# A hybrid decoder step on one core: the mixer's projections as pairs of column tiles with seven half products

## The chip, the core and the metric

The kernel runs on one core of a Trainium2 chip. The metric is the device time of one execution in microseconds. A core has a matrix engine (PE, with its weight loads shown as PEld), a vector engine (DVE), a scalar engine (ACT), GpSimd (POOL), and a sync engine (SP) that issues most of the transfers. Each engine works through its own list of instructions in order, and waits on semaphores that other engines raise.

## The reference

One layer of a decoder trunk, for 512 prompt tokens and 32 sample tokens (8 sequences of 4), 544 tokens in all, all in float32. Cut to what matters here:

```python
h = rmsnorm(x, g_mix)
proj = h @ w_in                       # 1024 -> 9216 columns
q, fg, inp, og, cb, cc, ch, ga, gb = split(proj)
o, s_new = hgrn2_scan(silu(q), kf(fg), inp, logf(fg), s_hg)     # 8 heads of 128 x 128
o = rmsnorm(o, g_hg_out) * silu(og)
y_a = o @ w_br_a                      # 1024 x 1024
conv = causal_conv3(cc * ch)          # per channel
y_b = (cb * conv) @ w_br_b            # 1024 x 1024
x = x + (sigmoid(ga) * y_a + sigmoid(gb) * y_b) @ w_out
x = x + hier_moe(rmsnorm(x, g_ffn))   # 32 experts, 2 per token
x = x + sigmoid(rmsnorm(x, g_ple) @ w_ple_gate) * (p @ w_ple_proj)
return rmsnorm(x, g_final)
```

## The kernel before

`schedule()` writes one list of events, and every engine walks it in the same order and issues its own part of each event. The first part of the program, up to `w_out`, is called the mixer here; behind it follow the routing, the experts and the last projection.

Ten projections are made in column tiles: `fg`, `q`, `cc`, `ch`, `cb`, `og`, `gb`, `ga` (from `w_in`), `yb` and `ya` (from `w_br_b` and `w_br_a`), eight tiles each, 80 in all. A tile has 128 output columns on the partitions and the 544 tokens beside them, in two halves of 272. PE makes it with 16 matmul instructions (8 blocks of the inner 1024 times 2 halves of the tokens, line 971), each of which the profile records as two matmuls; it fills two banks of PSUM. `v` is made the other way round, with the tokens on the partitions (lines 981 and 984). Weights come in chunks of 512 columns (2 MB) into two halves of the buffer `weights`. ACT or DVE takes a tile out of PSUM; ACT's copy for `fg` and `cc`, and a product with something on DVE for the rest.

`front(g)` stands for the four tiles each of `fg` and `q` and for `v` of one group of four heads. `attention(g)` is its scan, in steps. There are seven levels of a binary split. `lev` of a level makes decayed queries and keys with four two-input instructions on DVE (lines 787 to 793), two exponentials on ACT and a memset on POOL (line 536); `sc` multiplies them on PE (lines 1006 and 1009) and DVE copies the results into the attention matrix (lines 802 and 807). Queries and keys of a level have one buffer, so that `lev` of the next level waits until PE has made the last `sc` of this one, and the next `sc` waits for that `lev`. Then come `diag` (line 1015) and, for each head, `stA` (its key-value products, line 1030, from which DVE makes the state, lines 829 to 837) and `stB` (outputs and new sample states, lines 1042 to 1055, and DVE's lines 846 and 850). The sample state of a head is loaded once DVE is through with the head before.

`weave` lays projection tiles between these steps: 24 tiles of `cc`, `ch` and `cb` in the first group's scan, and `gb`, `yb` and `og` in the second's. For a tile of `ch` DVE multiplies, ACT makes five copies, and DVE convolves (lines 859 to 872). The rest of the tiles follow behind the second scan, with the per-head norms (`sq`, `stat`, `norm`) between them.

Of the kernel before, what the change touches and what calls it, by code (L numbers as in the profile page):

```python
# [19 lines left out]
I32 = mybir.dt.int32  # L20
U32 = mybir.dt.uint32
U8 = mybir.dt.uint8
ALU = mybir.AluOpType
# [35 lines left out]
def schedule():  # L59

    ev = [("xT", t) for t in range(NT)]

    def tiles(kind, g):
        return [(kind, j) for j in (range(NT) if kind == "v" else range(4 * g, 4 * g + 4))]
# [14 lines left out]
    def weave(steps, fill, levels):  # L79
# [3 lines left out]
        size = [1.0 if kind in COL or kind in ("yb", "ya") else 0.15 for kind, _ in fill]  # L83
        for i, s in enumerate(steps):
            out += s
            done += share[i] / sum(share) * sum(size)
            while n < len(fill) and sum(size[:n + 1]) <= done + 0.01:
# [20 lines left out]
TILE_KINDS = {"xT", "fg", "q", "v", "cc", "ch", "cb", "stat", "og", "gb", "yb", "ga", "ya"}  # L108
# [13 lines left out]
def layer(nc, a, o):  # L122
# [4 lines left out]
    chunks, chunk_of, last_tile = [], {}, {}  # L127
    tile_no, n = {}, 0
    for kind, x in ev:
        if kind not in TILE_KINDS:  # L130
            continue
        tile_no[kind, x] = n
        if kind not in ("xT", "stat"):
            g = x[0] if kind == "v" else x // 4
# [1724 lines left out]
```

## Time and profile before

| | us |
|---|---|
| median of 3 runs | 1317.22 (1316.95 to 1317.22) |
| the profiled execution | 1319.14, of which its span 1317.4 |
| PE busy in the span | 1226.1 (93%) |
| DVE, ACT, POOL busy | 477.9, 236.4, 89.7 |
| the mixer, from the first projection matmul to the first of `w_out` | 21.7 to 835.7 |

The page divides the span among the engines. Busy time of one engine says nothing on what it does in a given stretch, so the stretches are read apart: the scan of the first group lies between 114.7 and 361 us, that of the second between 455 and 660 us. In the views by time each row is a run of like instructions: start in us, how long they took together, engine, line, operation, output and inputs, shapes, count, and in brackets the engine's idle time before it with what ended it. A matmul instruction on float32 counts as two.

### The profile page before, as it was taken

How to read it: one execution, taken by the hardware profiler on the slowest of the kernel's cores; microseconds unless marked ns; L12 is line 12 of the kernel's file. 1: busy time of each engine (PE TensorE's matmuls, PEld its weight loads, DVE VectorE, ACT ScalarE, POOL GpSimd, SP SyncE). 2: the span in 40 equal slices, each digit the busy share in tenths (PEclk: the TensorE clock that was granted, in tenths of full speed). 3: DMA queues.
4: the chain of work that ended last, by engine and by line, in shares of the span. 5: the costliest groups of instructions: out<-in, count | busy, mean ns of one | idle time of the engine just before them, and what ended most of it. 6: DMA issues, size and time to landing. Idle time of an engine off the chain costs nothing. (4 is left out here: it accounts for less than half of the span.)

```text
span 1317.4 us, 14719 instructions
## 1 busy us (share of the span) xinstructions
PE 1226.1 (93%) x5983; PEld 860.5 (65%) x5983; DVE 477.9 (36%) x980; ACT 236.4 (18%) x414; POOL 89.7 (7%) x99
## 2 busy tenths in 40 slices
PE   5999999999999999999999999988699977888796
PEld 4668888877775888878777788544555534444342
DVE  3234375134214365424312211155433322322464
ACT  3232121010004221101212000011022221211222
POOL 0000000000000000000000000001212212121000
PEclk9999999998999999989899999999599998899998
DMA  6111110233122201221354414301489999998300
GB/s 239 64 64 64 64 65 0 80 100 102 47 84 88 86 1 64 81 88 47 98 169 164 175 64 160 128 32 67 159 330 379 376 383 393 386 391 331 139 33 36
DMA packets 76348, 191.77 MB, mean 146 GB/s; under 512 B 8774, under 2 KB 27030, under 8 KB 68088
## 3 DMA queue, kind: packets, MB, share of 16 engines
q1 hardware_dynamic: 70580, 181.72, 37.8%
q0 software_dynamic: 5440, 8.94, 2.1%
q8 instruction: 48, 0.79, 0.2%
q10 hardware_dynamic: 260, 0.16, 0.0%
q14 instruction: 20, 0.16, 0.0%
HBM read 180.68 MB, written 17.98 MB: 151 GB/s over the span
## 5 line engine op out<-in xcount | busy, mean ns | idle before, releaser
L971 PE MATMUL ps<-arena,weights 128*128 128x272 f32 x2560 | 613.0, 401 | 5.1 <-ACT arena L650 2.5
L971 PEld LDWEIGHTS ps<-arena,weights 128*128 128x128 f32 x2560 | 494.4, 194 | 119.0 <-issue 11.4
L1459 PE MATMUL ps<-arena 128*64 128x256 f32 x832 | 110.5, 425 | 21.8 <-DMA arena<-in_w_up 21.8
L1459 PEld LDWEIGHTS ps<-arena 128*64 128x64 f32 x832 | 64.2, 153 | 59.0 <-DMA arena<-in_w_up 23.5
L681 DVE TENSOR_SCALAR arena<-arena 128x544 f32<-128x544 f32 x32 | 14.2, 444 | 203.7 <-ACT arena L579 112.0
L1138 PE MATMUL ps<-weights,arena 128*128 128x512 f32 (+1 forms) x160 | 68.2, 629 | 2.1 <-PEq L437 2.1
L1546 DVE TENSOR_SCALAR arena<-arena 64x256 f32<-64x256 f32 x32 | 9.1, 285 | 157.1 <-ACT arena L1510 157.1
L1717 PE MATMUL ps<-arena 128*128 128x512 f32 (+1 forms) x160 | 63.0, 594 | 1.4 <-DVE arena L1786 1.4
L984 PE MATMUL ps<-weights,arena 128*128 128x512 f32 x128 | 55.3, 592 | 0.0
L1006 PE MATMUL ps<-arena 128*128 128x64 f32 x448 | 54.2, 275 | 0.6 <-DVE arena L793 0.6
L1006 PEld LDWEIGHTS ps<-arena 128*128 128x128 f32 x448 | 53.0, 192 | 2.4 <-DVE arena L793 1.1
L1138 PEld LDWEIGHTS ps<-weights,arena 128*128 128x128 f32 (+1 forms) x160 | 27.6, 186 | 38.3 <-issue 38.2
L1472 PE MATMUL ps<-arena 128*64 128x512 f32 x208 | 50.3, 604 | 0.6 <-DVE arena L1571 0.6
L1717 PEld LDWEIGHTS ps<-arena 128*128 128x128 f32 (+1 forms) x160 | 25.8, 174 | 36.3 <-issue 36.3
L536 POOL MEMSET arena<- 128x1024 f32 (+1 forms) x14 | 13.9, 991 | 512.7 <-PE ps L998 354.1
L984 PEld LDWEIGHTS ps<-weights,arena 128*128 128x128 f32 x128 | 24.3, 190 | 29.8 <-issue 29.7
L1419 POOL DMA_INDIRECT expert_rows<-arena x32 | 29.3, 916 | 197.9 <-DVE arena L1561 192.0
L1510 ACT ACTIVATE arena<-ps 64x256 f32<-64x256 f32 x32 | 12.1, 378 | 158.5 <-PE ps L1459 137.7
L802 DVE COPY_PREDICATED arena<-level_masks,ps 128x256 f32<-128x256 uint8 x56 | 28.2, 519 | 25.3 <-PE ps L1006 20.8
L1447 PEld LDWEIGHTS ps<-ident,arena 64*128 64x128 f32 (+1 forms) x256 | 21.4, 143 | 23.1 <-issue 10.8
L1447 PE MATMUL ps<-ident,arena 64*128 64x64 f32 (+1 forms) x256 | 29.9, 248 | 7.0 <-DMA arena<-h_rows,arena 5.8
L659 ACT ACTIVATE arena<-ps 128x544 f32<-128x544 f32 x16 | 10.0, 624 | 135.5 <-PE ps L971 135.5
(234 smaller groups left out, 1074.4 us busy)
## 6 DMA issues: line engine op xcount, KB each, us to landing
weights<-in_w_in SPq DMA_DIRECT2D x18, 2048.0 KB, 8.2
arena<-in_w_gate SPq DMA_DIRECT2D x26, 1024.0 KB
arena<-in_w_up SPq DMA_DIRECT2D x26, 1024.0 KB
arena<-in_w_down SPq DMA_DIRECT2D x26, 1024.0 KB
weights<-in_w_gate SPq DMA_DIRECT2D x6, 1024.0 KB
weights<-in_w_up SPq DMA_DIRECT2D x6, 1024.0 KB
weights<-in_w_down SPq DMA_DIRECT2D x6, 1024.0 KB
arena<-in_x_prompt SPq DMA_DIRECT2D x8, 512.0 KB, 8.3
```

Of the source, the lines that this page charges most:

```text
L536: nc.gpsimd.memset(v, 0.0).then_inc(kl_zeroed, 1)
L681: return v.tensor_scalar(x, x, 0.5, 0.5, ALU.mult, ALU.add)
L802: ins = v.copy_predicated(dst, lmask[:, l, :].rearrange("p (b i) -> p b i", i=hs), ps[:, b, 0:256].rearrange("p (b i) -> p b i", i=hs))
L971: ins = mm(ps[:, b + s, 0:HF], W[:, c % 2, k, col:col + P], src[:, k, s * HF:s * HF + HF], start=(k == 0), stop=(k == KT - 1))
L984: ins = mm(ps[0:TOK[t], b, :], hT[:, k, tok(t)], W[:, c % 2, k, :], start=(k == 0), stop=(k == KT - 1))
L1006: ins = mm(ps[:, b, 64 * c:64 * c + 64], Kl[:, h, c * P:c * P + P], Ql[:, h, 64 * c:64 * c + 64], start=True, stop=True)
L1138: ins = mm(ps[at_half(t, s), b + s, :], m[:, k, tok(t)], W[:, (c0 + s) % 2, k, :], start=(k == 0), stop=(k == KT - 1))
L1419: nc.gpsimd.indirect_dma_start(out=y_dram, out_offset=bass.IndirectOffsetOnAxis(ap=tb[0:CAP, e, 1:2], axis=0), in_=yo[s][0:CAP], in_offset ...
L1447: ins = tr(ps[:, k // 4, (k % 4) * P:(k % 4) * P + r], xg[s][0:r, k * P:k * P + P], ident[0:r, 0:r])
L1459: ins = mm(ps[u * UP:u * UP + CAP, 2 + s, 0:DE], xgT[s][:, k, :], w[e % 5][:, k, :], start=(k == 0), stop=(k == KT - 1))
L1472: ins = mm(ps[c * UP:c * UP + CAP, 4 + c, :], hidT[s][:, k, :], wdn[e % 5][:, k, 512 * c:512 * c + 512], start=(k == 0), stop=(k == 1))
L1717: ins = mm(ps[at_half(t, c), b + c, :], h3T[t % 2][:, k, 0:n], wpg[c][:, k, :], start=(k == 0), stop=(k == KT - 1))
```

## The change

Two column tiles are now made together, as the pairs of an output block of 256 columns by 544 tokens. The block is split in two by its columns, by the tokens and by the inner dimension, and made from seven products of a quarter's size instead of eight: `P1` to `P7`, each of 4 matmul instructions of 272 columns in one bank of PSUM. So a pair takes 28 instructions on PE (line 1055) in place of 32. Four of the products need sums of weight quarters, which GpSimd makes for the next pair while PE works on this one (`weight_sums`, 4 instructions of 128 x 512 a pair, 40 pairs), and four need sums of token quarters, which DVE makes once for each of the three inputs (`T`, 4 instructions of 128 x 1088). ACT copies `P1` and `P5` out (`take_parts`), and DVE adds up the quarters in seven instructions of 128 x 272 a pair (`add_up`). What DVE did to a tile straight from PSUM it does now from SBUF behind that, tile by tile. Weight chunks have 256 columns (1 MB) and three buffers, `v` is made in two halves of 256 columns, and the bookkeeping of PSUM goes by bank.

The list of events is another one too: each group's scan has six pairs between its steps (`cc`, `ch`, `cb`, twice), `gb` and the norms follow behind the second scan, then `og`, `ga`, `yb` and `ya`. The loads of the tokens for the residual stand at `ya`, those of four of the five first experts behind the mixer.

```diff
+        return [(kind, 2 * g), (kind, 2 * g + 1)]
 
     def front(g):
         v = [("v", (g, t)) for t in range(NT)]
-        return [*tiles("fg", g), ("gates", g), *v[0:2], ("gexp", g), ("kprep", g), *v[2:], *tiles("q", g), ("qprep", g)]
+        return [*pairs("fg", g), ("gates", g), *v[0:2], ("gexp", g), ("kprep", g), *v[2:], *pairs("q", g), ("qprep", g)]
...
-    ev += front(0)
-    ev += weave(attention(0), [x for g in range(2) for k in ("cc", "ch", "cb") for x in tiles(k, g)], 1.5)
-    ev += [("cvout", 0)]
-    ev += front(1)
-    yb = tiles("yb", 1)
-    ev += weave(attention(1), tiles("gb", 0) + tiles("yb", 0) + tiles("gb", 1) +
-                [yb[0], ("sq", 0), yb[1], ("sq", 1), yb[2], ("stat", 0), ("stat", 1), ("sq", 2), ("norm", 1), ("sq", 3),
-                 yb[3], ("stat", 2), ("stat", 3), ("norm", 3)] + tiles("og", 0), 1.0)
-    for j in (4, 6):
-        ev += [("sq", j), ("sq", j + 1), ("ga", j - 4), ("stat", j), ("stat", j + 1), ("ga", j - 3), ("norm", j + 1)]
-    ev += tiles("og", 1)
-    ev += [("pT", t) for t in range(NT)]
-    ev += tiles("ya", 0) + tiles("ga", 1) + tiles("ya", 1)
+    for g in range(2):
+        ev += front(g)
+        ev += weave(attention(g), [(k, 2 * g + p) for p in range(2) for k in ("cc", "ch", "cb")], 1.5)
+    ev += [("cvout", 0), ("T", 1)]
+    for p in range(4):
+        ev += [("sq", 2 * p), ("sq", 2 * p + 1), ("gb", p), ("stat", 2 * p), ("stat", 2 * p + 1), ("norm", 2 * p + 1)]
+    ev += pairs("og", 0) + pairs("og", 1) + pairs("ga", 0) + pairs("ga", 1) + [("T", 2)] + pairs("yb", 0) + pairs("yb", 1)
+    ev += [("ya", 0)] + [("pT", t) for t in range(NT)] + [("ya", 1), ("ya", 2), ("ya", 3)]
...
+PRODUCTS = ("P1", "P2", "P6", "P5", "P3", "P7", "P4")
...
+        if kind in PAIR_KINDS:
+            for i, role in enumerate(PRODUCTS):
+                use((role, kind, x), (first + i) % 4)
+            first += 7
...
+                    if c >= 3:
+                        kind, x, _ = chunks[c - 3]
+                        full(sp, (kind, x) if kind == "v" else ("P4", kind, x))
+                    sp.dma_start(Wc[buf_of[c]], chunks[c][2].rearrange("(k p) n -> p k n", p=P)).then_inc(w_loaded[buf_of[c]], 16)
...
+                def weight_sums(n):
+                    kind, p = pair_order[n]
+                    w = Wc[buf_of[chunk_of[kind, p][0]]]
+                    A11, A12, A21, A22 = (w[:, 4 * c:4 * c + 4, P * r:P * r + P] for r in range(2) for c in range(2))
+                    w_ready(pool, kind, p)
+                    for i, (role, x, y, op) in enumerate((("P5", A21, A22, ALU.add), ("P6", SW[:, 0], A11, ALU.subtract),
+                                                          ("P3", A12, SW[:, 1], ALU.subtract), ("P7", A11, A21, ALU.subtract))):
+                        if n:
+                            full(pool, (role, *pair_order[n - 1]))
+                        if 1 <= i <= 2:
+                            pool.wait_ge(s_ready, 4 * n + i)
+                        nc.gpsimd.tensor_tensor(SW[:, i], x, y, op).then_inc(s_ready, 1)
+
+                weight_sums(0)
                 for kind, x in ev:
+                    if kind in PAIR_KINDS and pair_no[kind, x] + 1 < len(pair_order):
+                        weight_sums(pair_no[kind, x] + 1)
...
+                def take_parts(kind, p):
+                    n = pair_no[kind, p]
+                    for i, role in enumerate(("P1", "P5")):
+                        b, freed = full(act, (role, kind, p))
+                        if n and role == "P1":
+                            taken(act, ("P2", *pair_order[n - 1])), taken(act, ("P6", *pair_order[n - 1]))
+                        elif n:
+                            act.wait_ge(quad_done, n)
+                        nc.scalar.activation(E[:, i, :], ps[:, b, 0:HF], ACT.Copy).then_inc(freed, 1)
...
+                def add_up(kind, p, d0, d1, ask=False):
+
+                    lo0, hi0, lo1, hi1 = d0[:, 0:HF], d0[:, HF:T], d1[:, 0:HF], d1[:, HF:T]
+                    b, freed = full(dve, ("P2", kind, p))
+                    taken(dve, ("P1", kind, p))
+                    v.tensor_tensor(lo0, ps[:, b, 0:HF], E[:, 0, :], ALU.add).then_inc(freed, 1)
+                    b, freed = full(dve, ("P6", kind, p))
+                    v.tensor_tensor(hi1, ps[:, b, 0:HF], E[:, 0, :], ALU.add).then_inc(freed, 1)
+                    taken(dve, ("P6", kind, p)), taken(dve, ("P5", kind, p))
+                    link(v.tensor_tensor(hi0, hi1, E[:, 1, :], ALU.add))
+                    b, freed = full(dve, ("P3", kind, p))
+                    v.tensor_tensor(hi0, ps[:, b, 0:HF], hi0, ALU.add).then_inc(freed, 1)
+                    if ask:
+                        tile_done(dve, kind, 2 * p)
+                        v.engine_nop().then_inc(d2a, 1)
+                    b, freed = full(dve, ("P7", kind, p))
+                    v.tensor_tensor(lo1, ps[:, b, 0:HF], hi1, ALU.add).then_inc(freed, 1)
+                    taken(dve, ("P7", kind, p))
+                    v.tensor_tensor(hi1, lo1, E[:, 1, :], ALU.add).then_inc(quad_done, 1)
+                    b, freed = full(dve, ("P4", kind, p))
+                    dve.wait_ge(quad_done, pair_no[kind, p] + 1)
+                    v.tensor_tensor(lo1, ps[:, b, 0:HF], lo1, ALU.add).then_inc(freed, 1)
+                    if ask:
+                        tile_done(dve, kind, 2 * p + 1)
+                        v.engine_nop().then_inc(d2a, 1)
+                    else:
+                        tile_done(dve, kind, 2 * p), tile_done(dve, kind, 2 * p + 1)
...
+                        b11, b12, b21, b22 = (src[:, 4 * c:4 * c + 4, HF * r:HF * r + HF] for c in range(2) for r in range(2))
+                        for i, (dst, p0, p1) in enumerate(((0, b12, b11), (1, b22, t4[:, 0]), (2, b21, t4[:, 1]), (3, b22, b12))):
+                            if 1 <= i <= 2:
+                                dve.wait_ge(t_ready, 4 * x + i)
+                            v.tensor_tensor(t4[:, dst], p0, p1, ALU.subtract).then_inc(t_ready, 1)
...
+                        add_up(kind, x, tmp[:, 0, :], tmp[:, 1, :])
+                        for j in (2 * x, 2 * x + 1):
+                            u = U[:, j % 2, :]
+                            us = u[:, 2 + TP:UW].rearrange("p (b t) -> p b t", b=NB)
+                            link(v.tensor_tensor(C[:, j, :], C[:, j, :], tmp[:, j % 2, :], ALU.mult))
+                            link(v.memset(u[:, 0:2], 0.0))
+                            v.engine_nop().then_inc(d2a, 1)
+                            for _ in range(5):
+                                from_act()
...
+                        for role, w4, x4, sums, t_need in (("P1", A11, B11, 0, 0), ("P2", A12, B21, 0, 0), ("P6", SW[:, 1], t4[:, 1], 2, 2),
+                                                           ("P5", SW[:, 0], t4[:, 0], 1, 1), ("P3", SW[:, 2], B22, 3, 0),
+                                                           ("P7", SW[:, 3], t4[:, 3], 4, 4), ("P4", A22, t4[:, 2], 0, 3)):
+                            b = empty((role, kind, x))
+                            if sums:
+                                pe.wait_ge(s_ready, 4 * n + sums)
+                            if t_need and n == 0:
+                                pe.wait_ge(t_ready, t_need)
+                            for k in range(4):
+                                ins = mm(ps[:, b, 0:HF], w4[:, k, :], x4[:, k, :], start=(k == 0), stop=(k == 3))
+                            ins.then_inc(bank_ready[b], 1)
```

How this moves instructions shows in three places. On PE, from the transposes of the keys (line 994 before, 1078 now) into the levels of the first scan; `x16` of line 971 is one tile, `x28` of line 1055 one pair. Before:

```order
L994 MATMUL ps<-ident,arena 128x128 x16
L998 MATMUL ps<-ident,arena 32x128 x4
L971 MATMUL ps<-arena,weights 128x272 x16
L1006 MATMUL ps<-arena 128x64 x16
L971 MATMUL ps<-arena,weights 128x272 x32
L1006 MATMUL ps<-arena 128x64 x16
L971 MATMUL ps<-arena,weights 128x272 x32
L1006 MATMUL ps<-arena 128x64 x16
```

And now, for the same steps and the two that follow (lines 1090 and 1093 are `sc`, 16 instructions of 128x64 to a level):

```order
L1078 MATMUL ps<-ident,arena 128x128 x16
L1082 MATMUL ps<-ident,arena 32x128 x4
L1090 MATMUL ps<-arena 128x64 x32
L1055 MATMUL ps<-arena,weights 128x272 x28
L1090 MATMUL ps<-arena 128x64 x32
L1055 MATMUL ps<-arena,weights 128x272 x28
L1090 MATMUL ps<-arena 128x64 x20
L1093 MATMUL ps<-arena 32x16
```

Before, each level's `sc` had one or two tiles in front of it; now two levels in a row stand together, then a pair.

On DVE, in the same scan, between the levels, around a tile of `ch`. Before, from the end of one `lev` over a tile's convolution to the copies of `sc`:

```order
L793 TENSOR_TENSOR arena<-arena 128x4x32x8
L859 TENSOR_TENSOR arena<-arena,ps 128x544
L861 MEMSET arena 128x2
L862 ISA
L868 TENSOR_SCALAR arena<-arena,gain_cols 128x512
L869 TENSOR_SCALAR arena<-arena,gain_cols 128x32
L871 SCALAR_TENSOR_TENSOR arena<-arena,gain_cols 128x512
L872 SCALAR_TENSOR_TENSOR arena<-arena,gain_cols 128x32
L871 SCALAR_TENSOR_TENSOR arena<-arena,gain_cols 128x512
L872 SCALAR_TENSOR_TENSOR arena<-arena,gain_cols 128x32
L802 COPY_PREDICATED arena<-level_masks,ps 128x32x8 x4
```

Now, the second of the pair's two convolutions (the first stands just ahead of it, with the same lines) and what follows it:

```order
L942 TENSOR_TENSOR arena<-arena 128x544
L943 MEMSET arena 128x2
L944 ISA
L950 TENSOR_SCALAR arena<-arena,gain_cols 128x512
L951 TENSOR_SCALAR arena<-arena,gain_cols 128x32
L953 SCALAR_TENSOR_TENSOR arena<-arena,gain_cols 128x512
L954 SCALAR_TENSOR_TENSOR arena<-arena,gain_cols 128x32
L953 SCALAR_TENSOR_TENSOR arena<-arena,gain_cols 128x512
L954 SCALAR_TENSOR_TENSOR arena<-arena,gain_cols 128x32
L884 COPY_PREDICATED arena<-level_masks,ps 128x64x4 x4
L869 TENSOR_TENSOR arena<-arena 128x1088
```

Both convolutions of a pair stand ahead of the copies of the next `sc` (line 884) and of the `lev` behind it (line 869 on), where one stood before.

On POOL, from the first memsets into the first scan. Before:

```order
L523 MEMSET arena 128x160x2
L536 MEMSET arena 128x4x4x64
L536 MEMSET arena 128x4x8x32
L536 MEMSET arena 128x4x16x16
L536 MEMSET arena 128x4x32x8
```

And now:

```order
L539 MEMSET arena 128x160x2
L552 ISA
L552 TENSOR_TENSOR weights<-weights 128x512 x20
L569 MEMSET arena 128x4x4x64
L569 MEMSET arena 128x4x8x32
L569 MEMSET arena 128x4x16x16
L552 TENSOR_TENSOR weights<-weights 128x512 x4
L569 MEMSET arena 128x4x32x8
```

The weight sums of a pair stand at the event of the pair before it, so those of `ch` stand between the memsets of the third and the fourth level.

## Rows read from the trace of the kernel before

**Rows 1.** The page, part 1: busy us, share of the span, instructions

```profile
PE 1226.1 (93%) x5983; PEld 860.5 (65%) x5983; DVE 477.9 (36%) x980; ACT 236.4 (18%) x414; POOL 89.7 (7%) x99
```

**Rows 2.** Stretches: us, busy PE, PEld, DVE, ACT, POOL; granted clock; DMA share, GB/s

```profile
114.70:361.00 246.30, 245.20 (x1226) 203.62 (x1224) 106.95 (x174) 32.27 (x71) 6.93 (x7) 0.96 0.21 68
```

**Rows 3.** Groups by line and form: count | busy us, mean ns | idle before, by releaser

```profile
L971 PE MATMUL ps<-arena,weights 128*128 128x272 f32 x2560 | 613.0, 401 | 5.1 <-ACT arena L650 2.5 <-DVE arena L754 1.6 <-DVE arena L717 1.0
...
L536 POOL MEMSET arena<- 128x1024 f32 x10 | 9.5, 953 | 456.4 <-PE ps L998 354.1 <-PE ps L1006 102.2
...
L750 DVE TENSOR_TENSOR arena<-arena,ps 128x544 f32<-128x544 f32 x8 | 5.8, 722 | 0.3
```

**Rows 4.** PE by time: the first four tiles of fg

```profile
21.72 29.57 PE L971 MATMUL ps<-arena,weights 128*128 128x272 f32 x128 [0.98 <-DVE arena L717]
```

**Rows 5.** PE by time: into the second scan, and a wait in the first

```profile
170.19 3.79 PE L1006 MATMUL ps<-arena 128*128 128x64 f32 x32 [0.63 <-DVE arena L793]
...
452.26 1.91 PE L994 MATMUL ps<-ident,arena 128*128 128x128 f32 x16
...
455.24 7.50 PE L971 MATMUL ps<-arena,weights 128*128 128x272 f32 x32
462.57 3.68 PE L1006 MATMUL ps<-arena 128*128 128x64 f32 x32
466.09 7.55 PE L971 MATMUL ps<-arena,weights 128*128 128x272 f32 x32
```

**Rows 6.** DVE by time: the same levels of the second scan

```profile
460.48 1.22 DVE L793 TENSOR_TENSOR arena<-arena 128x1024 f32<-128x1024 f32 x1
...
466.29 0.45 DVE L802 COPY_PREDICATED arena<-level_masks,ps 128x256 f32<-128x256 uint8 x1 [0.45 <-PE ps L1006]
...
470.45 1.22 DVE L793 TENSOR_TENSOR arena<-arena 128x1024 f32<-128x1024 f32 x1
```

**Rows 7.** DVE by time: a tile of ch, and a level of 1088 columns

```profile
170.05 0.71 DVE L859 TENSOR_TENSOR arena<-arena,ps 128x544 f32<-128x544 f32 x1
...
174.83 0.25 DVE L872 SCALAR_TENSOR_TENSOR arena<-arena,gain_cols 128x32 f32<-128x32 f32 x1
...
193.86 1.42 DVE L802 COPY_PREDICATED arena<-level_masks,ps 128x256 f32<-128x256 uint8 x4
...
199.35 1.29 DVE L793 TENSOR_TENSOR arena<-arena 128x1088 f32<-128x1088 f32 x1
```

**Rows 8.** PE and DVE by time: the first head of the first scan

```profile
258.87 1.05 PE L1030 MATMUL ps<-arena 128*128 128x128 f32 x8
...
267.10 0.61 PE L1042 MATMUL ps<-arena 128*128 128x128 f32 x4
...
270.96 1.98 PE L1055 MATMUL ps<-arena 32*128 32x512 f32 x4
...
261.32 1.21 DVE L837 TENSOR_TENSOR arena<-arena,small_consts 32x1024 f32<-32x1024 f32 x1
...
272.33 1.34 DVE L850 TENSOR_TENSOR arena<-arena,ps 128x512 f32<-128x512 f32 x2
```

**Rows 9.** Transfers issued from 298 to 300 us: KB, us from issue to landing

```profile
arena<-in_state_hgrn SPq DMA_DIRECT2D x1, 512.0 KB, 5.0
```

**Rows 10.** PE by time: the experts, before and behind waits for weights

```profile
1061.64 5.30 PE L1459 MATMUL ps<-arena 128*64 128x256 f32 x32 [4.04 <-DMA arena<-in_w_up]
...
1079.80 3.67 PE L1459 MATMUL ps<-arena 128*64 128x256 f32 x32 [2.30 <-DMA arena<-in_w_up]
...
1089.69 6.62 PE L1459 MATMUL ps<-arena 128*64 128x256 f32 x32 [3.05 <-DMA arena<-in_w_up]
```

**Rows 11.** Stretches of the experts and the routing, columns as in rows 2

```profile
934.00:940.00 6.00, 5.75 (x32) 4.52 (x30) 3.43 (x21) 0.68 (x3) 0.92 (x1) 0.50 0.07 22
1062.00:1064.00 2.00, 2.00 (x12) 1.12 (x10) 0.00 (x0) 0.00 (x0) 0.00 (x0) 0.50 1.00 414
```

**Rows 12.** PE by time: narrow matmuls of the routing at either clock

```profile
881.26 1.98 PE L1157 MATMUL ps<-arena 128*128 128x36 f32 x16 [1.11 <-ACT arena L1225]
...
922.95 3.63 PE L1157 MATMUL ps<-arena 128*128 128x36 f32 x16 [4.26 <-ACT arena L1225]
```

**Rows 13.** PE by time: a tile of ga behind the norms of two heads

```profile
685.60 14.93 PE L971 MATMUL ps<-arena,weights 128*128 128x272 f32 x64 [1.16 <-ACT arena L650]
```

More of the change, by code:

```diff
@@ L156, in use @@
         used[b] += 1
+    first = 0
+    for kind, x in ev:
+        if kind in PAIR_KINDS:
+            for i, role in enumerate(PRODUCTS):
+                use((role, kind, x), (first + i) % 4)
+            first += 7
+        elif kind in ("xT", "stat"):
+            for s in range(2):
+                use((kind, x, s), (first + s) % 4)
+            first += 2
+        elif kind == "v":
+            use((kind, x), first % 4)
+            first += 1
     for kind, x in ev:
@@ L366, in full, with taken, tile_done, w_ready @@
             return b, bank_freed[b]
+        def taken(eng, key):
+            b, i = bank_use[key]
+            eng.wait_ge(bank_freed[b], i + 1)
+        def tile_done(eng, kind, x):
+            p = x // 2
+            if x % 2 == 0:
+                taken(eng, ("P2", kind, p)), taken(eng, ("P3", kind, p))
+            else:
+                taken(eng, ("P4", kind, p))
+                eng.wait_ge(quad_done, pair_no[kind, p] + 1)
+        def w_ready(eng, kind, x):
+            for c in chunk_of[kind, x]:
+                eng.wait_ge(w_loaded[buf_of[c]], 16 * (nth_in_buf[c] + 1))
         def after_banks(eng, keys):
@@ L966, in _ @@
-                        pe.wait_ge(w_loaded[c % 2], 16 * (c // 2 + 1))
-                        src = {"yb": C, "ya": oT}.get(kind, hT)
-                        col = (x % 4) * P
-                        for k in range(KT):
-                            for s in range(2):
-                                ins = mm(ps[:, b + s, 0:HF], W[:, c % 2, k, col:col + P], src[:, k, s * HF:s * HF + HF],
-                                         start=(k == 0), stop=(k == KT - 1))
-                        ins.then_inc(tile_ready[n % 2], 1)
+                                taken(pe, ("xT", t, 0)), taken(pe, ("xT", t, 1))
@@ new lines, in _ @@
+                        s = {"yb": 1, "ya": 2}.get(kind, 0)
+                        if x == 0 and s:
+                            pe.wait_ge(t_ready, 4 * s + 4)
+                        n, src, t4 = pair_no[kind, x], (hT, C, oT)[s], TT[s]
+                        w = Wc[buf_of[chunk_of[kind, x][0]]]
+                        w_ready(pe, kind, x)
+                        A11, A12, A21, A22 = (w[:, 4 * c:4 * c + 4, P * r:P * r + P] for r in range(2) for c in range(2))
+                        B11, B12, B21, B22 = (src[:, 4 * c:4 * c + 4, HF * r:HF * r + HF] for c in range(2) for r in range(2))
@@ L986, in _ @@
-                        ins.then_inc(tile_ready[n % 2], 1)
+                        w_ready(pe, kind, x)
+                        wv = [Wc[buf_of[c]] for c in chunk_of[kind, x]]
+                        b = empty((kind, x))
+                        if TOK[t] <= UP:
+                            for k in range(KT):
+                                for u in range(2):
+                                    ins = mm(ps[u * UP:u * UP + TOK[t], b, 0:256], hT[:, k, tok(t)], wv[u][:, k, :], start=(k == 0),
+                                             stop=(k == KT - 1))
+                        else:
+                            for u in range(2):
+                                for k in range(KT):
+                                    ins = mm(ps[0:TOK[t], b, 256 * u:256 * u + 256], hT[:, k, tok(t)], wv[u][:, k, :], start=(k == 0),
+                                             stop=(k == KT - 1))
```

396 lines of the change are left out of this document (182 added, 214 removed).

## The prediction

> **What bounds the kernel now.** I read the engines' shares first [rows 1]: PE is busy for 93% of the span and DVE for 36%, so by the average PE is all that counts. An average hides what matters for this change, so next came the stretches [rows 2]: in the first scan PE is busy for 245.2 of 246.3 us, although DVE works on 107 us of chains that PE has to wait for. The groups by line [rows 3] show that the tiles' matmuls are half of all of PE's busy time (613.0 us) with 5.1 us idle before them. Last came PE's and DVE's rows by time in a scan [rows 5, 6]: a level's `sc` (3.7 us) alternates with a tile of 7.4 us, and DVE's chain for the next level runs beside the tile. So the mixer is bound by PE, but only because tiles lie over the scan's chains. What the change removes from PE counts in full where PE has other work, and what it takes away as cover costs in full.
>
> **Products.** Four tiles take 29.57 us [rows 4]: 0.231 us a matmul as recorded. A pair goes from 64 to 56 of these, from 14.8 to 12.9 us; 40 pairs save 40 x 8 x 0.231 = 73.9 us. This is at full clock; the clock comes as a term of its own.
>
> **Adds on DVE, copies on ACT.** Seven adds of 128x272 a pair. 128x544 from PSUM took 0.72 us [rows 3]; half the columns lie between 0.36 and 0.72, and I take 0.45, as most of the time goes by columns. That is 3.2 us in a pair's 12.9, and six of the seven lie beside products still to come. What is exposed is the last: 0.5 us behind the pair. Cover: the next matmuls, or where none follow it is counted below.
>
> **Weight sums on GpSimd.** No row shows POOL reading two operands. From below: half of a memset of 1024 columns (0.953 us [rows 3]), 0.48 us. From above: three streams in place of one, 1.4 us, and a two-input DVE instruction of 1.29 us [rows 7] in the way, 2.7 us. A pair leaves 12.9 / 4 = 3.2 us for each sum, and the first is needed by the third product of the next pair; so at both ends the sums are hidden and I take 1.4 us. The rule of the Trainium skill that speaks against this is in "GPSIMD Engine Reference", section "Performance versus the Vector engine": two-input arithmetic belongs on VectorE, GpSimd needs about twice its time. It gives 4497 ns for 2048 columns; an estimate from that is 1.1 us for 512, and 4.5 us a pair. No run here shows it yet; by it, as by the bounds from the rows, the sum stays as it is.
>
> **Cover taken from the scans.** This decides. In a group's scan there stood 24 and 18 tiles; now 6 pairs in each. Where two steps of the scan stand together on PE, it waits. At full clock, for one scan:
> - keys to the first level: from the first transpose to the end of `lev` 9.4 us (452.26 to 461.70 [rows 5, 6]), 0.45 more for the added instruction ahead of it; PE's own transposes take 3.0. Idle 6.9.
> - two further levels without a pair (the second and the fourth): from the end of `sc` (466.25) to that of `lev` (471.67), 5.4, plus the signal: 5.5 each [rows 5, 6], 11.0.
> - the level behind the pair of `ch`: a tile's convolution holds DVE for 5.03 us (170.05 to 175.08 [rows 7]), and two of them with the last add stand ahead of `sc`'s copies and the wide `lev` (6.8 us, 193.86 to 200.64). 0.5 + 10.1 + 6.8 = 17.4, less `sc`'s 3.7: 13.7.
> - the level after it, wide and uncovered: 0.45 + 0.2 + 5.36 = 6.0.
> - heads [rows 8]: `stA` to `stB` without a pair, 261.32 + 1.21 - 259.92 = 2.6, twice, 5.2; the state's adds behind `stB`, 273.67 - 272.94 = 0.7, twice, 1.5. Behind the second pair of `ch`: 0.5 + 10.1 + 1.2 + 1.3 = 13.1 less `stB`'s 5.8: 7.3. The load of a head's state takes 5.0 us to land [rows 9], about as long as `stA` and the head's first products then take: 0.8 for two heads.
>
> Sum 6.9 + 11.0 + 13.7 + 6.0 + 5.2 + 1.5 + 7.3 + 0.8 = 52.4 us; for two scans 104.8.
>
> **Small terms.** The norms of two heads let PE wait 1.16 us twice [rows 13]; now four times and behind more DVE work, some 1.7 each: 4 us more. The sums of tokens (12 x 1.3 us on DVE) lie beside products that don't need them. The last pair has four DVE instructions of 0.72 behind it, before two: 1.4. In all 6 us.
>
> **The clock.** Before, the tiles' 613.0 us hold 613.0 - 2560 x 0.231 = 21.6 us lost to a low clock. Waits bring such losses: after 3.05 and 4.04 us of idle 32 matmuls took 6.62 and 5.30 us, after 2.30 us 3.67 [rows 10]; the granted clock was then 0.50, 1.2 GHz [rows 11]. In a scan six waits are of 5.5 us or more. From below: six times 1.6 = 10 us a scan. From above: narrow matmuls leave the clock where it is (5.75 us busy of 6.00, and 0.50 throughout [rows 11]) and take nearly twice as long (3.63 against 1.98 us [rows 12]). Then `sc` behind a wait doubles: 3 x 3.5 + 2 x 4.7 = 19.9; the key products of three heads 2.7, two heads' `stB` 9.0; and five pairs start at half clock, 2.3 each (mean of 1.6 and 3.0), 11.5. Together 43 us. I take 34, nearer the row of narrow matmuls, without the two `stB`, which lie partly beside the state's load. For two scans 68, less the 21.6 that go: +46; ends -2 and +64.
>
> **The sum.** -73.9 + 104.8 + 6 + 46.4 = +83.3 us. The profiled execution took 1319.14 us, 1.7 outside its span of 1317.4; it becomes 1400.7 + 1.7 = 1402.4. It is 1.9 above the median of the runs, so 1400.5 for the median: **1400 us**. Routing and experts move by nothing: five experts are still loaded before the first is used, later than before but in a stretch with idle DMA.
>
> **Rivals.**
> *The clock hardly falls.* `sc` or the first matmuls of a pair restore it at once. For: in the first scan the mean clock was 0.96 with all those narrow `sc` [rows 2]. Against: rows 11. Time: 1317.2 + 36.9 - 2 = 1352 to about 1375.
> *The scan's chains cost little, and the change is faster.* The place is the levels: one wait in the first scan lasted only 0.63 us, behind a single tile and with a convolution on DVE [rows 5]. If the four waits of levels other than the one behind `ch` came to 0.63 each, a scan's idle is 52.4 - 23.9 + 2.5 = 31 us; with three falls of the clock of 1.6 us each the sum is -73.9 + 62 + 6 + 10 - 22 = -18: 1299 us. It decides from idle and clock together under 45 us a scan. Against: the 0.63 is what 7.55 us of tile left over of 8.2.
> *GpSimd is the bound.* If a sum takes 4.0 us (1.4 and two instructions of 1.29 on DVE ahead of it), a pair takes 16.0 and the 28 pairs outside the scans lose 3.1 each: 87 us, 1487. "SBUF — State Buffer" of the Trainium skill, section "Who interferes with whom", says that a VectorE instruction with two SBUF inputs and a GpSimd instruction that reads SBUF keep each other out; no run here shows it. Against: only two of the seven adds have both inputs in SBUF.
>
> **Chances.** The forecast's case 0.74 (1375 to 1425 us), the clock's rival 0.11, GpSimd 0.06, the faster case 0.06, of which 0.01 ends within 0.2% (2.6 us, about what can be told from no change), slower for a cause not named 0.03. Faster 0.05, same 0.01, slower 0.94. The range 1352 to 1432 reaches from the clock's lower end past its upper (1418) with 14 us for clashes of DVE and POOL that no row prices; it holds 0.85.
>
> **What would show it.** Line 1055 with 2240 matmuls of at least 517 us. PE's idle before line 1090 about 75 us in both scans together, released by DVE's line 875, with one wait near 14 us behind each first pair of `ch`; before lines 1114 and 1126 some 30. A granted clock of about 0.75 in the scans and 1.00 in `og` to `ya`. POOL's line 552 160 times at 1.1 to 2.7 us, and no wait of PE for it. It would be wrong if the scans show PE idle for under 45 us each with the clock, or if PE waits for POOL.

## The result, and the profile after

| | before | after |
|---|---|---|
| time, median of the runs | 1317.09 us | 1427.18 us (1422.81 to 1430.02) |
| ratio | | 1.0837, 95% interval 1.0806 to 1.0867 |
| span of the profiled execution | 1317.4 us | 1428.3 us |
| TensorE busy / idle in it | 1226.1 / 91.3 us | 1218.1 / 210.2 us |

The forecast was 1400 us in a range of 1352 to 1432: sign, mechanism and range hold, and the size is 27 us short. The page after, part 1 (columns as in [rows 1]):

```profile
PE 1218.1 (85%) x5791; PEld 881.3 (62%) x5791; DVE 648.4 (45%) x1277; ACT 259.7 (18%) x486; POOL 303.7 (21%) x259
```

These shares already hold the account. Idle time of PE grew by 210.2 - 91.3 = 118.9 us. Its busy time fell by only 8.0, though the work fell by the 73.9 us of the saved products: the other 65.9 are the same work at a lower granted clock. 118.9 - 8.0 = 110.9 us is the difference of the spans.

The two scans, as stretches (columns as in [rows 2]):

```profile
111.70:346.00 234.30, 179.46 (x803) 150.32 (x802) 114.53 (x180) 30.12 (x60) 36.40 (x30) 0.72 0.15 46
431.00:664.00 233.00, 176.98 (x814) 149.03 (x812) 116.14 (x184) 30.14 (x60) 39.32 (x32) 0.73 0.20 61
```

Where PE was busy for all but 1.1 us at a granted clock of 0.96 [rows 2], it now stands idle for 55 us of each scan, and the mean clock is 0.72. The groups by line (columns as in [rows 3]):

```profile
L1055 PE MATMUL ps<-arena,weights 128*128 128x272 f32 x2240 | 539.9, 404 | 6.0 <-ACT arena L686 5.3 <-DVE arena L783 0.7
...
L552 POOL TENSOR_TENSOR weights<-weights 128x512 f32<-128x512 f32 x160 | 214.2, 1349 | 559.9 <-PE ps L1055 503.2 <-DMA weights<-in_w_in 45.4
L1090 PE MATMUL ps<-arena 128*128 128x64 f32 x448 | 88.8, 381 | 76.4 <-DVE arena L875 76.4
...
L743 DVE TENSOR_TENSOR arena<-arena 128x272 f32<-128x272 f32 x40 | 44.4, 1110 | 71.1 <-ACT arena L608 71.1
L750 DVE TENSOR_TENSOR arena<-ps,arena 128x272 f32<-128x272 f32 x40 | 17.7, 442 | 52.9 <-PE ps L1055 52.9
L752 DVE TENSOR_TENSOR arena<-arena 128x272 f32<-128x272 f32 x40 | 17.7, 442 | 1.4
```

The pairs' matmuls fell from 613.0 us [rows 3] to 539.9. The levels' products (line 1090) wait 76.4 us for DVE's line 875, the last operation of a level. Lines 743 and 752 are the same addition in the same shape and take 1.11 and 0.44 us; an experiment below says why.

PE by time in the first scan shows idle and clock together; the rows that answer to [rows 5]:

```profile
122.07 7.09 PE L1090 MATMUL ps<-arena 128*128 128x64 f32 x32 [6.86 <-DVE arena L875]
134.63 7.09 PE L1090 MATMUL ps<-arena 128*128 128x64 f32 x32 [5.47 <-DVE arena L875]
141.52 15.50 PE L1055 MATMUL ps<-arena,weights 128*128 128x272 f32 x56
156.85 3.68 PE L1090 MATMUL ps<-arena 128*128 128x64 f32 x32
165.99 7.09 PE L1090 MATMUL ps<-arena 128*128 128x64 f32 x32 [5.46 <-DVE arena L875]
...
205.65 1.97 PE L1090 MATMUL ps<-arena 128*128 128x64 f32 x8 [14.08 <-DVE arena L875]
...
275.32 1.19 PE L1126 MATMUL ps<-arena 128*128 128x128 f32 x4 [2.80 <-issue]
...
279.13 3.58 PE L1134 MATMUL ps<-arena 128*128 128x4 f32 x16
...
317.55 2.08 PE L1114 MATMUL ps<-arena 128*128 128x128 f32 x8 [7.74 <-DVE arena L932]
```

Behind every wait of 5 us or more a level's 32 products take 7.09 us in place of 3.68 (in the two wide levels 8 take 1.97 in place of 1.10), and a pair behind them starts at half clock too (15.50 us against 13.0). Only behind a pair do the products take 3.68. That this is the clock, the stretches show (columns as in [rows 2]): a level behind a wait, and the end of the pair that follows.

```profile
122.10:129.10 7.00, 7.00 (x32) 6.87 (x32) 1.33 (x3) 0.00 (x0) 0.00 (x0) 0.50 0.01 2
149.00:156.80 7.80, 7.80 (x35) 6.47 (x35) 2.94 (x5) 0.40 (x1) 4.85 (x4) 1.00 0.01 2
```

A granted clock of 0.50 is 1.2 GHz, 1.00 is 2.4 GHz.

One place was not in the forecast: the start. DVE and POOL by time after, then PE:

```profile
15.54 1.23 DVE L407 TENSOR_SCALAR sum_sq<-sum_sq 128x3 f32<-128x3 f32 x1
...
17.00 1.11 DVE L413 TENSOR_TENSOR newton<-rstd 128x3 f32<-128x3 f32 x1
...
13.70 5.61 POOL L552 TENSOR_TENSOR weights<-weights 128x512 f32<-128x512 f32 x4 [9.96 <-DMA weights<-in_w_in]
...
22.07 4.67 PE L1032 MATMUL ps<-ident,arena 128*128 128x128 f32 x24 [4.33 <-ACT arena L599]
27.42 27.37 PE L1055 MATMUL ps<-arena,weights 128*128 128x272 f32 x112 [0.69 <-DVE arena L783]
```

DVE works out the tokens' scales on three columns; while POOL makes the first weight sums, these tiny operations take 1.1 to 1.2 us. PE waits 4.33 us for the tokens that ACT scales by them, and the first pair starts at 27.42 us, where the first tile started at 21.72 [rows 4].

### The profile page after: what moved, and what is told of

It is laid out like the page before. It is cut to its first block and busy times, and to the rows that moved or that the text cites. A ratio compares the mean times of both kernels' runs of the same rounds, so it can differ in the third digit from the quotient of the medians.

```text
span 1428.3 us, 15395 instructions
## 1 busy us (share of the span) xinstructions
PE 1218.1 (85%) x5791; PEld 881.3 (62%) x5791; DVE 648.4 (45%) x1277; ACT 259.7 (18%) x486; POOL 303.7 (21%) x259
## 5 line engine op out<-in xcount | busy, mean ns | idle before, releaser
L1055 PE MATMUL ps<-arena,weights 128*128 128x272 f32 x2240 | 539.9, 404 | 6.0 <-ACT arena L686 5.3
L1055 PEld LDWEIGHTS ps<-arena,weights 128*128 128x128 f32 x2240 | 439.1, 197 | 104.9 <-issue 10.8
L552 POOL TENSOR_TENSOR weights<-weights 128x512 f32<-128x512 f32 x160 | 214.2, 1349 | 559.9 <-PE ps L1055 503.2
L1090 PE MATMUL ps<-arena 128*128 128x64 f32 x448 | 88.8, 381 | 76.4 <-DVE arena L875 76.4
L1090 PEld LDWEIGHTS ps<-arena 128*128 128x128 f32 x448 | 84.8, 291 | 78.9 <-DVE arena L875 78.1
L1545 PE MATMUL ps<-arena 128*64 128x256 f32 x832 | 107.8, 418 | 24.5 <-DMA arena<-in_w_up 24.5
L608 ACT ACTIVATE arena<-ps 128x272 f32<-128x272 f32 x80 | 31.6, 396 | 377.0 <-PE ps L1055 377.0
L743 DVE TENSOR_TENSOR arena<-arena 128x272 f32<-128x272 f32 x40 | 44.4, 1110 | 71.1 <-ACT arena L608 71.1
L1070 PE MATMUL ps<-weights,arena 128*128 128x256 f32 x256 | 55.6, 379 | 0.0
L1070 PEld LDWEIGHTS ps<-weights,arena 128*128 128x128 f32 x256 | 48.6, 190 | 6.7
L739 DVE TENSOR_TENSOR arena<-ps,arena 128x272 f32<-128x272 f32 x40 | 17.6, 440 | 68.4 <-PE ps L1055 68.1
L750 DVE TENSOR_TENSOR arena<-ps,arena 128x272 f32<-128x272 f32 x40 | 17.7, 442 | 52.9 <-PE ps L1055 52.9
```

The source lines that it names most:

```text
L552: nc.gpsimd.tensor_tensor(SW[:, i], x, y, op).then_inc(s_ready, 1)
L608: nc.scalar.activation(E[:, i, :], ps[:, b, 0:HF], ACT.Copy).then_inc(freed, 1)
L743: link(v.tensor_tensor(hi0, hi1, E[:, 1, :], ALU.add))
L1055: ins = mm(ps[:, b, 0:HF], w4[:, k, :], x4[:, k, :], start=(k == 0), stop=(k == 3))
L1070: ins = mm(ps[0:TOK[t], b, 256 * u:256 * u + 256], hT[:, k, tok(t)], wv[u][:, k, :], start=(k == 0), stop=(k == KT - 1))
L1090: ins = mm(ps[:, b, 64 * c:64 * c + 64], Kl[:, h, c * P:c * P + P], Ql[:, h, 64 * c:64 * c + 64], start=True, stop=True)
```

## The experiments

Theory: the change takes cover from the scans, and waits and the half clock they bring cost more than the products save. Rivals: the seven-product pair is dear in itself (adds on DVE, sums on POOL); DVE's work bounds the scans wherever it stands; GpSimd holds DVE up throughout. Each time is a median; each ratio is against runs of the kernel before on the same chip, whose medians lay between 1317.0 and 1319.8 us, so that times from different chips can be compared to some 3 us.

**Pairs in two pieces.** The same arithmetic in another order: four products of a pair, then three, each piece behind a step of the scan.

```diff
-        share = [levels if i <= LEV + 1 else 1.0 for i in range(len(steps))]
+        fill = [e for pair in fill for e in (pair, ("rest", pair))]
+        at = [*range(LEV), LEV + 1, LEV + 2, LEV + 4, LEV + 6, LEV + 8]
...
+                out.append(fill[at.index(i)])
```

> Each pair that lies over a scan is issued in two pieces, four products and then three, one piece behind each of the first seven level steps, one behind the causal blocks and one before each stB; no arithmetic changes. Cover theory (waits that lost their fill, and the half clock that they bring, are what the change costs): the two bare level waits of 5.5 us and the 6.9 us one behind the keys go, the waits behind the two convolutions stay at some 7 us each, idle per scan falls from 53 to about 25 us and most of the 43 us per scan at half clock with it: about 1325 us (1300 to 1370). Rival (the seven-product pair is dear in itself, by its adds on VectorE and its sums on GpSimd): the same sums and adds are still there, 1410 to 1435 us.

Measured 1325.61 us, ratio 1.0061 (1.0032 to 1.0089). 102 us came back with every sum and add in place. The page's part 1:

```profile
PE 1183.7 (89%) x5791; PEld 853.1 (64%) x5791; DVE 665.5 (50%) x1277; ACT 259.1 (20%) x486; POOL 321.2 (24%) x259
```

PE's idle time fell from 210.2 to 1323.5 - 1183.7 = 139.8 us, its busy time by 34 us. This rules out that the sums and adds of the pairs are what costs the 110 us.

**The convolution later.** Pairs whole; the taps of a `ch` tile stand behind the next level's work on DVE.

```diff
+    def late(ev):
...
+                return late(ev[:a + 1] + [("taps", 2 * x)] + ev[a + 1:b + 1] + [("taps", 2 * x + 1)] + ev[b + 1:])
```

> Pairs stay whole; only the three-tap convolution of each ch tile is put behind the next level step's VectorE work (or the next stA's) instead of ahead of it. Cover theory: the waits of 14.1 and 7.7 us per scan fall to about 6 and 2, 27 us in two scans, with 10 to 20 us less at half clock: 1380 to 1400 us. Rival (VectorE's work is the bound of the scans, wherever it stands): what one wait loses the next gains, 1420 to 1430 us.

Measured 1394.27 us, ratio 1.0582 (1.0551 to 1.0614). The longest wait of the levels is now 6.9 us, that of the keys, and PE's idle time fell by 31.8 us (210.2 to 1392.6 - 1214.2 = 178.4). Its busy time fell by only 3.9 us, where 10 to 20 at half clock were expected to go.

```profile
PE 1214.2 (87%) x5791; PEld 877.7 (63%) x5791; DVE 648.0 (47%) x1277; ACT 259.2 (19%) x486; POOL 304.0 (22%) x259
```

What cost was the place of DVE's work in the order: its amount is the same.

**Both.**

> Both edits together. Cover theory: idle per scan about 12 us, little half clock: 1285 us (1255 to 1330), so below the kernel before, since the products' saving of 74 us is no longer spent. Rival (seven-product pairs cost by adds and sums): not under 1400 us.

Measured 1303.55 us, ratio 0.9887 (0.9861 to 0.9914): 1.1% less than before, though 18 us over the 1285 expected. PE by time:

```profile
113.35 7.50 PE L1093 MATMUL ps<-arena,weights 128*128 128x272 f32 x32
120.69 3.68 PE L1128 MATMUL ps<-arena 128*128 128x64 f32 x32
124.21 5.72 PE L1093 MATMUL ps<-arena,weights 128*128 128x272 f32 x24
133.00 7.09 PE L1128 MATMUL ps<-arena 128*128 128x64 f32 x32 [3.07 <-DVE arena L902]
```

Behind four products nothing waits here. Behind three (5.72 us) PE waits 3.07 us more, though a bare wait was only 5.46: DVE's work for a level had become longer. The cause shows when the products are dealt out singly, below.

**No weight sums.** The 160 operations on POOL are left out, and the products that read them read plain quarters (so the projections' values are not the reference's).

```diff
-                weight_sums(0)
...
-                        for role, w4, x4, sums, t_need in (("P1", A11, B11, 0, 0), ("P2", A12, B21, 0, 0), ("P6", SW[:, 1], t4[:, 1], 2, 2),
...
+                        for role, w4, x4, sums, t_need in (("P1", A11, B11, 0, 0), ("P2", A12, B21, 0, 0), ("P6", A11, t4[:, 1], 0, 2),
...
```

> GpSimd's 160 weight sums are left out; the products that read them read plain quarters of the weights (so the projections' values are not the reference's), all else stands. Cover theory: GpSimd is hidden but for the start, where VectorE's small operations and the first pair gain 5 to 6 us, and VectorE's two-input add gains 0.6 us in each of 40 pairs, nearly all of it hidden: 1410 to 1422 us. GpSimd theory (the sums hold VectorE up all through the scans): 1370 us or less.

Measured 1415.59 us, ratio 1.0746 (1.0707 to 1.0785): 11.6 us less than after. In its groups the levels' waits have not moved, and the addition that took 1.11 us takes 0.44:

```profile
L1074 PE MATMUL ps<-arena 128*128 128x64 f32 x448 | 88.8, 381 | 76.4 <-DVE arena L859 76.4
...
L727 DVE TENSOR_TENSOR arena<-arena 128x272 f32<-128x272 f32 x40 | 17.7, 442 | 71.1 <-ACT arena L592 71.1
```

So the sums do hold DVE up, 26.7 us in that line alone, but in this order not where PE waits for it.

**The first sums later.** POOL waits with its first four sums until DVE has the scales.

```diff
+                            v.engine_nop().then_inc(scales_ready, 1)
...
+                pool.wait_ge(scales_ready, 1)
                 weight_sums(0)
```

> The changed kernel, but GpSimd's first four weight sums wait until VectorE has the tokens' scales (a matter of 3 us). Contention theory: VectorE's scales take 0.16 us an operation again, the first pair starts near 22 us instead of 27.4, and the sums, done by about 22 us, still come ahead of the first product that reads them: 1421 to 1424 us. Rival (the start is late for another reason, or the first pair waits for its sums instead): 1426 to 1430 us.

Measured 1415.72 us, ratio 1.0727 (1.0695 to 1.0759), 11.5 us less than after where 3 to 6 were expected, and all that leaving every sum out gives. DVE and PE by time:

```profile
14.61 0.16 DVE L408 TENSOR_SCALAR sum_sq<-sum_sq 128x3 f32<-128x3 f32 x1
...
22.43 25.91 PE L1058 MATMUL ps<-arena,weights 128*128 128x272 f32 x112 [1.47 <-DVE arena L786]
```

The start is 5.0 us earlier, and the first pairs take 25.91 us where 27.37 stood: after, the first six of their matmuls had taken 3.06 us, 0.51 each in place of 0.23, which is about the pace of half clock. The other 5 us lie in the first scan and the projections behind it (319.5 us from the first keys to the second after, 314.0 here); no wait is shorter there, so it is the clock, and why it stood higher stays open. In both kernels the same products behind the same wait came at either clock: in the changed one line 1134 of the second head took 3.58 us in the first scan and 1.95 in the second.

**Waits filled.** Matmuls of no use ahead of what waits; the waits themselves stay.

```diff
+                FILL = {("sc", 0): 20, ("sc", 1): 16, ("sc", 3): 16, ("sc", 5): 44, ("sc", 6): 18, ("stB", 1): 8, ("stB", 3): 8, ("stA", 3): 22}
...
+                    for _ in range(n):
+                        mm(ps[:, bank, 0:HF], ident[:, :], hT[:, 0, 0:HF], start=True, stop=True)
```

> The changed kernel with matmuls of no use (identity by tokens, 128x272, into the bank that the next pair will take) in the bare waits of each scan: 20 ahead of level 0's products, 16 ahead of levels 1 and 3, 44 behind the first ch pair, 18 ahead of level 6, 8 ahead of two stB, 22 ahead of the last stA; each block is sized at some two thirds of its wait at full clock, so no wait ends later. The waits are as long as before. Clock theory (half of the loss is the half clock that follows a wait): the level products fall from 7.1 to 3.7 us, 43 us per scan at half clock become 10 or less: 1345 to 1375 us. Rival (the waits alone cost, the clock follows something else): 1415 to 1430 us.

Measured 1405.32 us, ratio 1.0655 (1.063 to 1.068), which settles nothing: a matmul instruction counts as two in the profile, and I had sized the blocks by one. They took 152.8 us where some 105 were to fill. Again at the right size:

> As the run with filled waits, with blocks of the right size: in its trace a 128x272 matmul shows as two passes of 0.233 us, so its blocks were twice as long as meant (152.8 us in all for some 105 of waits) and the waits ended later by that. Now 14, 11, 11, 29, 12, 5, 5 and 15 matmuls of 0.47 us, each block just shorter than its wait; the waits stay. Clock theory: level products 3.7 us throughout and 43 us per scan at half clock down to 10 or so: 1345 to 1375 us. Rival (time is lost by the waits alone): 1415 us or more.

Measured 1369.87 us, ratio 1.041 (1.0375 to 1.0445), as the clock theory has it. PE by time:

```profile
113.08 6.58 PE L1028 MATMUL ps<-arena,ident 128*128 128x272 f32 x28
120.11 3.79 PE L1101 MATMUL ps<-arena 128*128 128x64 f32 x32 [0.44 <-DVE arena L875]
123.73 5.26 PE L1028 MATMUL ps<-arena,ident 128*128 128x272 f32 x22
129.37 3.79 PE L1101 MATMUL ps<-arena 128*128 128x64 f32 x32 [0.38 <-DVE arena L875]
132.99 13.05 PE L1066 MATMUL ps<-arena,weights 128*128 128x272 f32 x56
```

The blocks' group, and the page's part 1:

```profile
L1028 PE MATMUL ps<-arena,ident 128*128 128x272 f32 x408 | 107.8, 426 | 0.0
...
PE 1255.2 (92%) x6199; PEld 907.3 (66%) x6199; DVE 646.8 (47%) x1277; ACT 260.3 (19%) x486; POOL 304.1 (22%) x259
```

With 107.8 us of useless work in place of 100.3 us of idle time (210.2 to 1365.1 - 1255.2 = 109.9), 57 us came back. That prices the half clock by itself. Without the blocks PE was busy for 1255.2 - 107.8 = 1147.4 us, 70.7 less than after.

**The kernel before with less fill.** Eight products, single tiles, but 12 of `cc`, `ch`, `cb` in each scan.

```diff
-    ev += weave(attention(0), [x for g in range(2) for k in ("cc", "ch", "cb") for x in tiles(k, g)], 1.5)
+    ev += weave(attention(0), [x for k in ("cc", "ch", "cb") for x in tiles(k, 0)], 1.5)
...
+    ev += weave(attention(1), [x for k in ("cc", "ch", "cb") for x in tiles(k, 1)], 1.5)
```

> The kernel before, eight-product tiles and all, with only the fill of the changed kernel over its scans: 12 tiles of cc, ch, cb per scan (88.7 us of matmuls), and the gb, yb and og tiles behind the second scan; tiles stay singles of 7.4 us. Cover theory: two bare waits per scan (6.9 and 5.5 us) and one behind a ch tile, some 22 us idle and 15 at half clock per scan: 1317 + 65, about 1380 us (1350 to 1400), though no seven-product pair is in it. Rival (the pairs themselves are what costs): 1310 to 1335 us.

Measured 1393.29 us, ratio 1.0572 (1.0538 to 1.0607). PE by time:

```profile
123.49 7.09 PE L1005 MATMUL ps<-arena 128*128 128x64 f32 x32 [6.35 <-DVE arena L794]
130.37 9.83 PE L972 MATMUL ps<-arena,weights 128*128 128x272 f32 x32
140.04 3.68 PE L1005 MATMUL ps<-arena 128*128 128x64 f32 x32
...
197.69 1.97 PE L1005 MATMUL ps<-arena 128*128 128x64 f32 x8 [9.27 <-DVE arena L794]
...
PE 1253.7 (90%) x5983; PEld 884.4 (63%) x5983; DVE 477.7 (34%) x980; ACT 236.4 (17%) x414; POOL 89.5 (6%) x99
```

76 us are lost without a seven-product pair anywhere: idle 91.3 to 139.7, busy 27.6 more for the same work (last row: the page's part 1). The first scan, from its keys to the end of its last head, lasts 189.5 us here with 11 tiles inside (81 us) and 221.8 after with five pairs inside (64 us). Singles of 7.4 us cover five of the seven levels and lumps of 12.9 cover two; and one convolution stands ahead of a level here, two after (waits of 9.27 and 14.08 us). How much of the difference is due to which, no run separates.

**Products dealt out singly.** Four products to each level wait, across the borders of pairs, the taps late and the first sums late.

```diff
+SIZES = [4] * 9 + [3] * 2
...
+        todo = [(k, p, role) for k, p in fill for role in PRODUCTS]
+        sizes = dict(zip([*range(LEV), LEV + 2, LEV + 4, LEV + 6, LEV + 8], SIZES))
...
+                out.append(("piece", tuple(todo[:sizes[i]])))
```

> Products of the pairs over a scan are dealt out singly, four to each of the seven level waits (7.4 us each) and 4, 4, 3, 3 ahead of the stB, across the borders of pairs; the convolution stands behind the next level step, and the first weight sums wait for the scales. Cover theory: of the 13 us idle per scan that are left with pieces of four and three, 3 x 1.7 go, 5 us of half clock with them, and 5 at the start: 1283 us (1270 to 1295). Rival (with the waits covered VectorE's work is the bound of the scans): 1300 us, no better than pieces of four and three.

Measured 1290.23 us, ratio 0.9775 (0.9754 to 0.9797): 13 us better and inside the range, but not for its reason: the first scan lasts 171.9 us, with pieces of four and three 172.6. Of the 11.5 us between the two profiled executions 4.7 lie at the start, 3 in the rest of the mixer, and 3.6 from `w_out` on, which this edit does not touch. DVE in two levels, then POOL:

```profile
147.02 1.23 DVE L924 TENSOR_TENSOR arena<-arena 128x1024 f32<-128x1024 f32 x1 [0.23 <-DVE arena L939]
148.17 2.30 DVE L926 TENSOR_TENSOR arena<-arena 128x1024 f32<-128x1024 f32 x1
150.39 2.30 DVE L928 TENSOR_TENSOR arena<-arena 128x1024 f32<-128x1024 f32 x1
...
163.53 1.22 DVE L926 TENSOR_TENSOR arena<-arena 128x1024 f32<-128x1024 f32 x1
...
147.29 8.73 POOL L575 TENSOR_TENSOR weights<-weights 128x512 f32<-128x512 f32 x4
```

In the level where POOL's sums run the operations take 2.30 us, in the next 1.22. With a pair dealt out over several levels its sums had come to stand in one of them; in the changed kernel they ran behind the level's operations (line 875 took 1.24 us in the mean). It also fits the 3.07 us in the run with both edits, where the last three operations of a level took 1.70 us in the mean.

**The sums behind the levels.** The same, and over a scan POOL's sums wait until DVE has the level in hand ready.

```diff
+                    levels += kind == "lev"
+                    if kind == "piece" and done:
+                        pool.wait_ge(lev_ready, 2 * levels)
```

> The kernel that deals the products out singly, and GpSimd's weight sums over a scan wait until VectorE has the level in hand ready. In the trace without that wait the level's three last operations take 2.3 us each where the sums run and 1.22 where they don't, in three or four levels per scan, 3.3 us a level. Contention theory: all levels at 1.22 us, the waits under four products (7.5 us) gone, the clock nearly full over the scans (of 172 us per scan 10 idle and 24 lost at half clock): 1240 us (1225 to 1265). Rival (the scans' dips of the clock have another cause, such as the 64-column products): 1280 to 1292 us.

Measured 1272.83 us, ratio 0.9657 (0.9625 to 0.9688): 17 us less: 8 us above the range of the theory and 7 below that of its rival, so neither holds in full. PE, POOL and the page's part 1:

```profile
119.57 7.55 PE L1093 MATMUL ps<-arena,weights 128*128 128x272 f32 x32
126.96 3.68 PE L1152 MATMUL ps<-arena 128*128 128x64 f32 x32
...
189.81 1.67 PE L1152 MATMUL ps<-arena 128*128 128x64 f32 x8 [2.04 <-DVE arena L934]
...
125.24 5.35 POOL L575 TENSOR_TENSOR weights<-weights 128x512 f32<-128x512 f32 x4 [4.49 <-DVE arena L934]
...
PE 1160.1 (91%) x5791; PEld 834.8 (66%) x5791; DVE 650.1 (51%) x1277; ACT 258.7 (20%) x486; POOL 305.3 (24%) x259
```

Four sums take 5.35 us in place of 8.73, the level operations of 1024 columns are all back at 1.22 us in the mean, the first four levels follow each other without a wait, and the first scan lasts 162 us. That is the theory's mechanism; what it had too high is the clock that this gives back. Against the kernel before, PE is busy for 66.0 us less and idle for 19.6 more: 46 us of the 73.9 are kept. What is left in the scans stands at the two last levels and at the heads' products.

**One step more.** The sums also behind the taps, and 0.8 us of useless matmuls ahead of three `stA`.

> The last kernel with two more edits: over the scans the weight sums also wait for a convolution that stands ahead of them on VectorE (in its trace the small tap operations took 1.13 us instead of 0.25 beside the sums, and a 2.25 us wait of TensorE followed), and two matmuls of no use (0.8 us) stand ahead of three stA of each scan, where TensorE waited 0.8 us and ran the 512-column state products before it at half clock (3.7 us instead of 2.0). Theory: per scan 3 us of waits from the first and 5 to 7 us from the second, 1257 us (1250 to 1268). Rival (sums held back make the next pair wait, and so short a wait does nothing to the clock): 1269 to 1276 us.

Measured 1271.98 us, ratio 0.9642 (0.9592 to 0.9691): no gain that can be told. The first scan is 6 us shorter. Of that 2 us were lost again up to `w_out`, and 4 behind it, where PE took 417 us for work that had taken it 412. I don't know why the clock was lower there.

## Why the prediction held, and where its size was off

- *Products.* 1.85 us a product, 12.9 a pair: 13 pairs in a row (`og` to `ya`, 728 matmuls) took 167.07 us, 12.85 each. The 73.9 us are there.
- *Adds.* 0.44 against 0.45 us. One of the seven took 1.11, hidden as well: without the sums it took 0.44, and the waits of the levels stayed.
- *Weight sums.* 1.35 against 1.4 us; PE waits nowhere for POOL. What the step missed is that a sum has a price for its neighbour. "A pair leaves 12.9 / 4 = 3.2 us for each sum" was asked of PE alone; at the start DVE's scales stood beside the sums, and PE waited for those. That was 11 of the 27 us (first sums later), of which 5.0 are seen at the start. The page "SBUF — State Buffer" of the Trainium skill, section "Who interferes with whom", says that a VectorE instruction with two SBUF inputs and a GpSimd instruction that reads SBUF exclude each other. The trace agrees: 1.11 against 0.44 us with and without sums, 2.30 against 1.22 in a level; and four sums (5.35 us) and three level operations (3.66) that take 9.0 us one after the other took 8.73 side by side. I had weighed the rule only as a bound on POOL's own pace, and only for the two adds with both inputs in SBUF, not for the operations of the levels and the scales, which are of that kind too.
- *Idle in a scan.* Forecast 6.9, 5.5, 5.5, 13.7, 6.0, 2.6 twice, 7.3; measured in the first scan 6.86, 5.47, 5.46, 14.08, 6.33, 2.80 twice, 7.74. Both scans' waits before line 1090 come to 76.4 us (75 forecast), those before 1114 and 1126 to 18.6 + 11.2 (30 forecast). No wait of PE ended with the state's load (0.8 forecast). In all idle grew by 118.9 us, 110.8 forecast; 3.0 of the rest went with the late start.
- *Small terms.* 6 forecast, some 5 measured: PE waits 5.3 us behind the norms (2.5 before) and 4.2 ahead of `w_out` (2.1 before).
- *The clock.* This is the term that was mis-sized: +46 forecast, 65.9 measured by the busy times, which with the 8 us of idle makes the 27. The rows gave 43 us a scan as the upper end, which is 86 - 21.6 = 64 net; I took 34 and left out the two heads' `stB`, "which lie partly beside the state's load". That was the step that failed: no such wait came, and these products ran at half clock (3.58 us where 1.95 would do). By their lines, over both scans, the levels' products lost 35 us more than before (40 forecast), the key products 6 (5), the pairs 1 net (1.4), and all heads' `stB` 16 (18 in the upper end, nothing in the forecast). The other 7 or so lie outside these terms. Narrow products mostly left the clock where it was, as [rows 12] had it and the mean of 0.96 had not; they did not always: in the second scan the second head's came back from 0.50 (594 to 597 us) to 1.00 (597.1 to 599) among themselves.
- *The range.* It held by its last 14 us, which were put there for clashes of DVE and POOL "that no row prices": 1427 lies above 1418, the upper end of the clock. That such a clash came was foreseen, that it came at the start was not.
- *The rivals.* That the clock hardly falls is refuted (57 us came back when the waits were filled). That the chains cost little failed at its place: the bare levels took 5.5 us each, not 0.63. GpSimd as the bound is refuted by the kernel without sums. Yet "faster" was a few changes of order away, and the experiments end below the 1299 us of that rival's case.

## What to carry to other kernels

Work that covers another engine's chain has two prices, its own time and the wait it hides. Before making it cheaper or moving it, count the waits it covers, and deal it out in pieces about as long as one wait: the same products and adds took 1427 us in lumps of 12.9 us, 1326 in pieces of 7.4 and 5.6, and 1273 with VectorE's convolution and GpSimd's sums moved out of the way as well. Price a wait of TensorE with the half clock that follows it, and an operation moved to GpSimd with what it does to VectorE beside it.

## What the runs showed of the hardware

- A GpSimd addition of 128x512 with both inputs in SBUF took 1.35 us, 2.2 beside VectorE's work on SBUF (four in 8.73). VectorE's operations beside it grew by 0.7 to 1.1 us, the small ones as much as the large: three columns from 0.16 to 1.1 or 1.2, 272 columns from 0.44 to 1.11 in the mean, 1024 columns from 1.22 to 2.30. Operations with one SBUF input could be held up too (a scale by a constant of three columns, 1.23 us).
- 32 matmuls of 64 columns in a row, with no gaps, stayed at half clock (granted clock 0.50) for their 7.09 us behind a wait of 5.5 us, and took 3.68 to 3.79 where matmuls of 272 columns stood in place of the wait, useful or not. In the changed kernel TensorE lost 66 us more than before to the lower clock.
